# Second chunk's keys reversed, one score product for two chunks, in a hybrid decoder layer

### What does this kernel compute?

```python
def gla_chunk(S, q, k, g, v):
    G = jnp.cumsum(g, axis=2)
    diff = G[:, :, :, None, :] - G[:, :, None, :, :]
    decay = jnp.exp(jnp.where(causal[:, :, None], diff, -jnp.inf))
    A = jnp.einsum('nhtd,nhsd,nhtsd->nhts', q, k, decay)
    o = jnp.einsum('nhts,nhsv->nhtv', A, v) + jnp.einsum('nhtd,nhdv->nhtv', q * jnp.exp(G), S)
...
def trunk_layer(...):
    h = rmsnorm(x, n1)
    z = h @ w_in                               # u | q | f | i | gate
    y_pool, pool_new = pool_mix(z[..., :D_POOL], ...)      # window means over 2, 4, 8, 16 rows
    y_rec, S_new = hgrn2_mix(z[..., D_POOL:], ...)         # gla_chunk, 4 heads of 128
    x = x + jnp.concatenate([y_pool, y_rec], axis=-1) @ w_out
    y_ffn, conv_new = conv_ffn(rmsnorm(x, n2), ...)
    return x + y_ffn, ...
```

### What was edited?

The keys of the second chunk are held in reversed order (ScalarE turns them; TensorE turns the rows of its values by a product with a reversed identity). Then the rows whose keys a level needs in the one chunk are those it does not need in the other, and one 128x128 tile holds both: ScalarE packs the second chunk's keys into it. A level takes one product per head, with the queries of both chunks as its moving columns. The masks grow and come in a transfer of ScalarE's queue. The fourth pooling unit moves behind the products of level 6. VectorE, not GpSimd, splits the first query unit; it splits the third and fourth ahead of and inside the tree of decay sums, and the flag's product moves behind the second query unit.

```diff
 def level_products(n):
     if n == 0:
         pe.wait_ge(q_taken, HEADS)
+        pe.wait_ge(keys_right, 1)
...
+    pe.wait_ge(keys_packed, l + 1)
...
     for h in range(HEADS):
-        for w in range(2):
-            moving = query[:, h, CHUNK[w]].rearrange("p (n t) -> p n t", t=2 * half)[:, :, half:]
-            out = level_scores(n)[:, 2 * h + w, :].rearrange("p (n t) -> p n t", t=half)
-            last = mm(out, k_level[l][:, h, w * P:(w + 1) * P], moving, True, True)
+        moving = query[:, h, SMALL:M].rearrange("p (n t) -> p n t", t=2 * half)[:, :, half:]
+        out = level_scores(n)[:, h, :].rearrange("p (n t) -> p n t", t=half)
+        last = mm(out, k_level[l][:, h, 0:P], moving, True, True)
...
 for g in range(HEADS):           # query units; FLAG_AT 1 -> 2
+    if g == 3:
+        pe.wait_ge(v_taken, 4)
+        mm(ps[:, B_V[3], :], back, v_tok[:, 1, :], True, True).then_inc(v_done, 1)
     features(U_Q + g, B_Q[g], MAIN)
...
-pool_inputs(3)
 level_products(6)
+pool_inputs(3)
...
 def keep_keys(l):                # ScalarE
-    A.copy(blocks(k_level[l + 1], l)[1], blocks(k_level[l], l)[1]).then_inc(keys_right, 1)
+    own.mark(A.copy(first_chunk(k_level[l + 1], l, 1), first_chunk(k_level[l], l, 1)))
+    A.copy(second_chunk(l, l + 1, 1), second_chunk(l, l, 1)).then_inc(keys_right, 1)
+    own.settle()
+def turn_keys():
+    act.wait_ge(k_ready, HEADS)
+    A.copy(keys_back[:, :, :], bass.AP(last.tensor, last.offset, [p, heads, [-1, P]])).then_inc(keys_right, 1)
+def pack_keys(l):
+    act.wait_ge(keys_right, l + 2)
+    A.copy(first_chunk(k_level[l], l, 1), second_chunk(l, l, 0)).then_inc(keys_packed, 1)
...
+act.wait_ge(v_done, 5)           # before the branch
+A.copy(v_tok[:, 1, :], ps[:, B_V[3], :]).then_inc(v_taken, 1)
 act.dma_start(s_in[:, :, :], state_rec).then_inc(state_loaded, 16)
+act.dma_start(masks_raw, tables[:, C_MASK:C_END]).then_inc(state_loaded, 16)
+turn_keys()
 keep_keys(0)
...
 def reach_keys(l):               # VectorE
-    v.tensor_tensor(blocks(k_level[l + 1], l)[0], blocks(k_level[l], l)[0], siblings(own_decays(l), l)[1],
+    own.mark(v.tensor_tensor(first_chunk(k_level[l + 1], l, 0), first_chunk(k_level[l], l, 0), later_decays(l, 0), ALU.mult))
+    if l == 0:
+        dve.wait_ge(keys_right, 1)
+    v.tensor_tensor(second_chunk(l, l + 1, 0), second_chunk(l, l, 0), later_decays(l, 1),
                     ALU.mult).then_inc(keys_left, 1)
...
 clamp(0); clamp(1)
+lo(8)
...
-pool.wait_ge(f_scaled, 1)        # GpSimd
-lo(U_Q)
```

More of the change, by code:

```diff
@@ L94 @@
 C_COUNT = C_SEG + 2
-C_MASK = C_COUNT + 2 * len(WINDOWS)
-C_END = C_MASK + P + LEVELS * P // 2
+C_BACK = C_COUNT + 2 * len(WINDOWS)
+C_MASK = C_BACK + P
+C_END = C_MASK + LEVELS * P
 V_N1, V_N2, V_FG, V_SCALE, V_GN, V_CW, V_CB, V_LB = 0, 8, 16, 24, 28, 29, 29 + 3 * FT, 29 + 4 * FT
@@ L111, in level @@
         return (s // (2 * h) == q // (2 * h)) & (s % (2 * h) < h) & (q % (2 * h) >= h)
-    t[:, C_MASK:C_MASK + P] = np.eye(P)
+    t[:, C_BACK:C_BACK + P] = np.eye(P)[::-1]
     for n in range(LEVELS):
         queries = np.flatnonzero(np.arange(P) % 2 ** (n + 1) >= 2 ** n)
-        t[:, C_MASK + P + n * P // 2:C_MASK + P + (n + 1) * P // 2] = level(2 ** n)[:, queries]
+        at = C_MASK + n * P
+        t[:, at:at + P // 2] = level(2 ** n)[:, queries]
+        t[:, at + P // 2:at + P] = level(2 ** n)[::-1, queries]
     for i in range(SMALL):
@@ L164, in trunk @@
         qg = sb("qg", [P, KD, M])
-        tab = sb("tab", [P, C_END])
+        tab = sb("tab", [P, C_MASK])
         vec = sb("vec", [P, V_END])
@@ L258, in trunk @@
         pooled = part("pooled", HEADS, M)
+        keys_back = pooled[:, :, 0:P]
         s_halo, s_mid, s_end, s_in, s_dec = (part("s", HEADS, P) for _ in range(5))
@@ L262, in trunk @@
         k1_few, q0_few, q1_few = (part("few", HEADS, SMALL) for _ in range(3))
+        masks_raw = part("masks", LEVELS * P)
+        masks = masks_raw.bitcast(I32)
         at = room["at"]
@@ L269, in trunk @@
         ps = ctx.enter_context(nc.psum_tensor("ps", [P, 8, 512], F32))
-        ident, ones, tri = (tab[:, c:c + P] for c in (C_IDENT, C_ONES, C_TRI))
-        masks = tab[:, C_MASK:C_END].bitcast(I32)
+        ident, ones, tri, back = (tab[:, c:c + P] for c in (C_IDENT, C_ONES, C_TRI, C_BACK))
         one = tab[:, C_ONES:C_ONES + 1]
@@ L320, in trunk @@
         rows_padded = sem("rows_padded")
-        masks_loaded, sq1_summed, sq2_summed, y_pool = (
-            sem("masks_loaded"), sem("sq1_summed"), sem("sq2_summed"), sem("y_pool"))
+        keys_packed, sq1_summed, sq2_summed, y_pool = (
+            sem("keys_packed"), sem("sq1_summed"), sem("sq2_summed"), sem("y_pool"))
         f_scaled, f_under = sem("f_scaled"), sem("f_under")
@@ L338, in low_on_dve @@
         def low_on_dve(u):
-            if u == U_Q:
-                return False
             if u < U_G or U_UP <= u < U_UP + 2:
@@ L381, in trunk @@
         STAT_STEP = 1
-        FLAG_AT = 1
+        FLAG_AT = 2
         B_F, B_V, B_STAT, B_TOTAL = (0, 1, 2, 3), (4, 5, 6, 7), 7, 4
@@ L402, in level_scores @@
         def level_scores(n):
-            return ps[:, B_LEVEL[n], :].rearrange("p (c t) -> p c t", c=2 * HEADS)
+            return ps[:, B_LEVEL[n], :].rearrange("p (h t) -> p h t", h=HEADS)
         def h_stats(j):
@@ L421, in siblings, with first_chunk, second_chunk, later_decays @@
             return [d.broadcast_to([P, HEADS, d.shape[2], 2 ** l]) for d in pairs(t)]
+        def first_chunk(t, l, side):
+            return blocks(t[:, :, 0:P], l)[side]
+        def second_chunk(l, level, side):
+            return blocks(k_level[level][:, :, P:2 * P] if level else keys_back, l)[1 - side]
+        def later_decays(l, chunk):
+            d = own_decays(l)
+            p, heads, one_apart = [list(e) for e in d.ap]
+            n, half = P >> l, 2 ** l
+            first, step = (2 * n - 1, -2) if chunk else (1, 2)
+            return bass.AP(d.tensor, d.offset + first, [p, heads, [step, n // 2], [0, half]])
         def own_decays(l):
@@ L469, in _ @@
                 unit(u)
-            sp.dma_start(tab[:, C_MASK:C_END], tables[:, C_MASK:C_END]).then_inc(masks_loaded, 16)
             sp.dma_start(wp[:, :, :], w_pool).then_inc(small_loaded, 16)
@@ L609, in level_products @@
                             out = ps[:, B_LEVEL[0] + h // 2, (h % 2 * 2 + w) * P:(h % 2 * 2 + w + 1) * P]
-                            last = mm(out, k_level[0][:, h, w * P:(w + 1) * P], q_t[:, h, CHUNK[w]], True, True)
+                            last = mm(out, (k_level[0][:, h, 0:P], keys_back[:, h, :])[w], q_t[:, h, CHUNK[w]], True, True)
                     last.then_inc(scores_done, 1)
@@ L614, in level_products @@
                 pe.wait_ge(query_ready, l + 1)
+                pe.wait_ge(keys_packed, l + 1)
+                pe.wait_ge(keys_right, l + 1)
                 if l:
                     pe.wait_ge(keys_left, l)
-                    pe.wait_ge(keys_right, l)
                 if n == 1:
@@ L666, in turned @@
                     pe.wait_ge(keys_left, LEVELS)
-                    pe.wait_ge(keys_right, LEVELS)
+                    pe.wait_ge(keys_right, LEVELS + 1)
                     pe.wait_ge(few_keys, 1)
@@ L734, in _ @@
             for g in range(HEADS):
-                pe.wait_ge(v_taken, g + 1)
+                pe.wait_ge(v_taken, 5 if B_G[g] == B_V[3] else g + 1)
                 features(U_G + g, B_G[g], MAIN)
@@ L755, in _ @@
             increments(1)
+            level_products(6)
             pool_inputs(3)
-            level_products(6)
             turned(3)
@@ L852, in _ @@
             with general_history(pe, "pe", fork):
-                pe.wait_ge(v_taken, 4)
+                pe.wait_ge(v_taken, 5)
                 pe.wait_ge(hist["weights"], 16 * 8)
@@ L1003, in keep_keys @@
                 act.wait_ge(keys_left, l)
-                act.wait_ge(keys_right, l)
-                A.copy(blocks(k_level[l + 1], l)[1], blocks(k_level[l], l)[1]).then_inc(keys_right, 1)
+                act.wait_ge(keys_right, l + 1)
+                own.mark(A.copy(first_chunk(k_level[l + 1], l, 1), first_chunk(k_level[l], l, 1)))
[3 more added lines that the diff above has]
+                act.wait_ge(k_ready, HEADS)
+                last = keys[:, :, XW - 1:XW]
+                p, heads, one_apart = [list(d) for d in last.ap]
+                A.copy(keys_back[:, :, :], bass.AP(last.tensor, last.offset, [p, heads, [-1, P]])).then_inc(keys_right, 1)
+            def pack_keys(l):
+                act.wait_ge(keys_right, l + 2)
+                if l == 0:
+                    act.wait_ge(scores_done, 1)
+                A.copy(first_chunk(k_level[l], l, 1), second_chunk(l, l, 0)).then_inc(keys_packed, 1)
             gates(0)
@@ L1104, in _ @@
             take_history(1)
+            pack_keys(0)
             hi(16)
+            pack_keys(1)
             take_gate(2)
             hi(17)
+            pack_keys(2)
             take_gate(3)
@@ L1111, in _ @@
```

(49 more changed lines are left out.)

### What did one profiled run look like?

How to read it: one execution, slowest core, us unless ns; L and a number is a source line. 1 busy time by engine, 2 the same in 40 slices (tenths; PEclk the granted TensorE clock), 3 DMA queues, 4 the chain that set the end, 5 groups by cost and what they waited for, 6 DMA issues and landing times.

```text
span 354.2 us, 6481 instructions; the slowest of 8 cores (350.5 to 354.2 us)
## 1 busy us (share of the span) xinstructions
PE 335.0 (95%) x2566; PEld 324.3 (92%) x2566; DVE 246.3 (70%) x358; ACT 189.1 (53%) x299; POOL 220.4 (62%) x210
## 2 busy tenths in 40 slices
PE   3999997999999999999999999999999999999980
PEld 2997887999999899999899999999999999999970
DVE  3697889884879685878789898887878665132105
ACT  4782796476422445844665655556465556444310
POOL 1002002983999265696899999999899767446302
PEclk9999999999999999999999999999999999999997
DMA  7982932643316045555455555555555555555003
GB/s 201 302 277 71 266 145 71 199 127 114 118 62 65 4 133 198 177 168 187 153 179 179 182 179 176 181 186 175 186 171 190 175 186 178 188 176 191 28 2 126
DMA packets 19231, 55.53 MB, mean 157 GB/s; under 512 B 3958, under 2 KB 5622, under 8 KB 19196
## 3 DMA queue, kind: packets, MB, share of 16 engines
q1 hardware_dynamic: 17312, 54.63, 48.8%
q10 hardware_dynamic: 1884, 0.43, 0.7%
HBM read 53.34 MB, written 1.70 MB: 155 GB/s over the span
## 4 chain that ended last, share of the span: by engine, by line
PE 80%; DVE 12%; ACT 3%; issue 2%; DMA 1%; POOL 1%; SPq 0%; DVEq 0%; ACTq 0%
PE ps L498 80%; DVE w_both L371 1%; DMA w_raw<-in_weights 1%; DVE gate_decay L1376 1%; DVE conv L1665 1%; DVE tree L1393 1%; DVE x L1690 1%; DVE tree L1391 1%; POOL act_f L1849 1%; DVE tree L1229 1%; DVE rstd L1233 1%; DVE tree L1382 1%; DVE tree L1432 1%; DVE gate_decay L1401 1%; ACT conv L1161 1%
## 5 line engine op out<-in xcount | busy, mean ns | idle before, releaser
L498 PE MATMUL ps<-h_hi,w_both 128*128 128x262 f32 (+1 forms) x896 | 165.6, 286 | 1.5 <-DVE w_both L371 1.5
L498 PEld LDWEIGHTS ps<-h_hi,w_both 128*128 128x128 f32 x896 | 138.8, 189 | 2.1 <-issue 1.9
L371 POOL TENSOR_TENSOR w_both<-w_raw,w_both 128x1024 fp32r<-128x1024 f32 x43 | 108.2, 2521 | 49.6 <-DVE keys L1372 31.6
L498 PE MATMUL ps<-h_lo,w_both 128*128 128x262 f32 (+1 forms) x448 | 127.4, 284 | 0.0
L354 ACT CAST w_both<-w_raw 128x1024 fp32r<-128x1024 f32 x86 | 88.7, 1039 | 18.5 <-DMA w_raw<-in_weights 18.3
L498 PEld LDWEIGHTS ps<-h_lo,w_both 128*128 128x128 f32 x448 | 85.1, 190 | 0.0
L371 DVE TENSOR_TENSOR w_both<-w_raw,w_both 128x1024 fp32r<-128x1024 f32 x43 | 62.5, 1456 | 30.8 <-ACT w_both L354 30.8
L498 PE MATMUL ps<-act_hi,w_both 128*128 128x262 f32 x352 | 64.4, 284 | 0.0
L498 PEld LDWEIGHTS ps<-act_hi,w_both 128*128 128x128 f32 x352 | 54.6, 189 | 0.0
L498 PE MATMUL ps<-act_lo,w_both 128*128 128x262 f32 x176 | 50.0, 284 | 0.0
L1665 DVE SCALAR_TENSOR_TENSOR conv<-ext,vec,conv 128x262 f32<-128x262 f32 x22 | 29.3, 1331 | 17.9 <-ACT conv L1161 17.9
(11 more groups left out here) (209 smaller groups left out, 482.1 us busy)
## 6 DMA issues: line engine op xcount, KB each, us to landing
w_raw<-in_weights SPq DMA_DIRECT2D x92, 512.0 KB, 3.4
x<-in_x_win SPq DMA_DIRECT2D x1, 1048.0 KB, 12.0
w_raw<-in_weights SPq DMA_DIRECT2D x4, 256.0 KB, 5.8
x_raw<-in_x_win SPq DMA_DIRECT2D x4, 224.0 KB, 5.6
x_raw<-in_x_win SPq DMA_DIRECT2D x2, 448.0 KB, 9.6
out_y<-x SPq DMA_DIRECT2D x2, 393.0 KB, 3.3
tab<-in_tables SPq DMA_DIRECT2D x1, 288.0 KB, 12.2
out_y<-x SPq DMA_DIRECT2D x1, 262.0 KB, 3.4
```

Of the source, the lines that this page charges most:

```text
L371: v.tensor_tensor(unit_lo(u), unit_raw(u), unit_hi(u).bitcast(F32), ALU.subtract).then_inc(done, 1)
L498: return nc.tensor.matmul(out, lhs, rhs, start=first, stop=last)
```

### How long did it take before?

| | before |
|---|---|
| time, median of 3 | 356.22 us |
| profiled execution | 356.06 us, slowest core's span 354.2 us |
| PE busy | 335.0 us, 95% |
| DVE, ACT, POOL busy | 246.3, 189.1, 220.4 us |
| chain that ended last | PE 80%, DVE 12%, ACT 3% |

### What was expected?

TensorE was taken to bound the stretch from query units to output projection, then to wait for GpSimd; 0.5 us slack, 0.3 us earlier gate unit and 0.4 us less contention gave 1.2 us, so 355.0 us, range 352.7 to 357.0.

### What happened to the run time?

The kernel now needs 1.9% more time.

The changed kernel takes 363.11 us (median of 4, 362.84 to 363.47) against 356.30 us before (median of 4 as well): a ratio of 1.0186 (95% interval 1.0156 to 1.0216), 6.8 us slower.

The account below looks back on a forecast made before the run.

Parts of the forecast that it names:

- Half the passes, about 0.85 us less per level: Level scores: eight passes per head instead of sixteen free about 0.85 us in each of seven levels, 6 us in all.
- TensorE will wait for GpSimd at the last pooling product: Ahead of three of four outputs: GpSimd's order and work stay unchanged, so TensorE waits there instead of working on scores.
- The wait costs its length and no more: Last pooling product: TensorE's time freed in scores becomes waiting for GpSimd; no further cost was counted.
- The sum: Whole kernel: 0.5 us slack behind GpSimd, 0.3 us earlier last gate unit, 0.4 us less contention: 1.2 us gained.
- The last gate unit ends up to 1 us earlier, which lets GpSimd start 0.3 us earlier: End of the gate units: the last ends 0 to 1 us earlier, counted as 0.3 us of the gain.
- less contention: A term of the forecast gain, 0.4 us, with GpSimd's order and amount of work unchanged.
- the 0.5 us of slack behind it: Between GpSimd's end at 116.5 us and TensorE's last pooling product at 117.04: 0.5 us counted as gain.
- The losing side of the forecast, 357.3 us: Key reversal and split copies delay zeroth scores and third gate unit's split 1.5 us, GpSimd likewise; no separate chance given.
- Moving the flag and VectorE's splits frees the 1.46 us wait ahead of the second query unit: Query stage: frees TensorE's 1.46 us wait there and a shorter one ahead of the third query unit.
- ScalarE's third issue and key copies hold the zeroth scores: ScalarE: third issue (0.65 us), key reversal (0.7 us) and split copies come first, so zeroth scores start hardly earlier.
- 0.5 us for the reversing product: TensorE's product reversing the values: some 0.5 us, taken off the 6 us freed in the level scores.

### Why was the prediction wrong?

The kernel took 363.1 us where 355.0 us was forecast, in a range of 352.7 to 357.0 us, and it became slower by 1.9% instead of about 0.3% faster.

**Main cause.** TensorE, faster in its scores, comes to the last pooling product 1.42 us ahead of GpSimd, 4.3 us after the end of an earlier wait of 1.60 us for VectorE. Behind the two its granted clock falls from 1.00 to 0.50 (2.4 to 1.2 GHz) on every core, for 3 to 4 us on four of them and for 10 to 14 us on the other four. On the slowest core the stretch from the first pooling product to the output projection takes 17.4 us instead of 10.3. Three runs show it. With that one product moved behind the second head's outputs, so that TensorE has work while GpSimd finishes, the clock stays up and the kernel takes 356.4 us. With useless products in the two waits the clock stays up, the stretch takes 12.0 us and the kernel 358.1 us; so of the 7.1 us lost in the stretch some 5.4 are the clock's and some 1.7 the waiting's. And the old kernel, with GpSimd delayed so that TensorE waits 3.12 us at the same place, falls to 0.50 for 7 to 17 us on each core otherwise at full clock. The Trainium skill, "TensorE: Matmul & The Clock Gate", Part 1, says that a gate passes half or all of the clock by how busy the engine has been recently; the changed kernel's trace agrees, with 0.50 and 1.00.

Point by point:

- *Half the passes, about 0.85 us less per level.* Right: a level takes 0.91 us instead of 1.73. From the first level's scores to the first pooling product, 2.9 us are left of it (27.1 us for 30.0); part of the rest is new waits for VectorE, the largest 1.60 us.
- *TensorE will wait for GpSimd at the last pooling product.* Right, and in the right place: GpSimd ends its pooling at 116.83 us, against 116.51 before, and TensorE waits 1.42 us for it.
- *The wait costs its length and no more.* This is the step that failed. The sum counted the wait as gain not had; it never asked what idle time does to the clock. The forecast's own picture, a faster TensorE that stands still in a stage of small products, was what brings it down, and that cost some 5 us.
- *The last gate unit ends up to 1 us earlier, which lets GpSimd start 0.3 us earlier.* This step failed too, and the clock does not explain it: with the waits filled and the clock up, 358.1 us is still above the range. Counted from the first query unit, on the slowest core before and after, GpSimd starts its split of the last pooling unit at 38.4 us instead of 35.7, 2.7 us later. It then takes 27.3 us instead of 28.2 to the end of its pooling, a gain of 0.9 us where 0.4 was forecast for less contention, and the 0.5 us of slack behind it is used up as forecast. Together the last pooling product starts 1.35 us later, where the sum had it 1.2 us earlier. The losing side of the forecast, 357.3 us, had GpSimd start 1.5 us late; so its path came true as well, though not by the key reversal and copies that it named but by the next point.
- *Moving the flag and VectorE's splits frees the 1.46 us wait ahead of the second query unit.* That wait went, but it had been 1.4 us on three cores only and 0 to 0.6 us on the other five, and the stage as a whole became longer: from the first query unit to the first level's scores 33.9 us instead of 31.2. VectorE hands a small copy of the keys to GpSimd ahead of its tree of decay sums, GpSimd starts its masking and its split at once, and the tree's six sums take 7.67 us instead of 2.17. The branch that TensorE takes on VectorE's flag behind the tree, and with it the first gate unit, comes later, behind a new wait of 1.77 us. With the pooling product moved and the handover put back behind the tree, the sums take 2.13 us, the stage 30.7 us, and the kernel 353.2 us instead of 356.4. So this second fault costs 3.2 us with the clock kept up. The Trainium skill, "SBUF — State Buffer", section "SBUF: two separate sides", says that a VectorE operation with two inputs in SBUF and a GpSimd operation that reads SBUF hold one pair of ports in turn, each for its whole instruction. The trace agrees: the pair of sums that takes 1.15 us alone takes 4.52 and ends at 59.54, just after GpSimd's two operations end at 59.26.
- *ScalarE's third issue and key copies hold the zeroth scores (the first product of queries by keys, which waits for the query activations) back.* Mostly wrong. With the handover late, issue and copies are all there, and only one core of eight still waits for the query activations, 0.42 us, where seven waited 0.7 to 1.0 us in the changed kernel. There it was mainly the late branch.
- *0.5 us for the reversing product.* It takes 0.88 us until the next product.

Putting back the whole order of the query stage, without moving the pooling product, did not help (362.7 and 364.0 us): TensorE came earlier, waited 3.10 us for GpSimd instead of 1.42, and lost the clock all the same. That separates the two faults: what is saved ahead of a GpSimd chain that hardly moves is worth nothing until the wait at its end has other work in it.

What stays open: why four cores get their clock back after 3 to 4 us and four after 10 to 14 with the same waits, and whether the 1.42 us wait alone, without the one of 1.60 us before it, would be enough. Neither was tried.

### What carries over to other kernels?

When work is taken off TensorE, follow the engine it will then wait for, and price that wait twice: its length, and the granted clock behind it, which is read from narrow stretches, since at half the clock TensorE is shown as fully busy. A product that depends on the slowest chain belongs behind work that depends on nothing of it; here one place in the order was worth 6.7 us. And a handover that lets GpSimd start earlier is not free: look at what two-input operations VectorE has in that time.

### What did the runs show of the hardware?

- Two waits of 1.60 and 1.42 us, with 4.3 us of work between them, were followed by the half clock on all eight cores; the 1.60 us wait alone, in the runs with the product moved, on none that was otherwise at full clock. Of four cores held at 0.81, two fell to 0.50 for 3.4 us, some 6 us behind a lone wait of 1.22 us.
- Once halved, the clock stayed so for 10 to 14 us on four cores although TensorE had no idle time left in the records (7.00 of 7.00 us busy); the same small products kept 1.00 where no wait stood before them.
- A wait of about 1.75 us ahead of the dense gate units also halved the clock, for 3 to 4 us, on one core of eight in the changed kernel and on two of eight when the product was moved; the others kept 1.00 through the same wait. So one wait of that length can be enough.
- Six sums of VectorE took 7.67 us beside GpSimd's two-input operations and 2.13 us without them, a factor of 3.6.
